# A fused attention and expert layer on eight cores: the last expert slots and the closing norm, with one diagonal on ScalarE, half of the squares on VectorE and one product on GpSimd

## The chip, the cores and the metric

The kernel runs on the eight NeuronCores of one Trainium2 chip. The cores run the same program on different tokens and exchange nothing. The metric is device time in microseconds (us) of the slowest core. An execution is made of what the profiler sees between a core's first and last instruction (its span) and a little around it.

## What is computed

One layer of a diffusion backbone on 512 latent tokens of width 1024 with 256 context tokens: a mixer (latent attention and a pooling branch, merged by gates) and then an expert layer, which is the part that matters here. Every token chooses 16 experts in each of 8 heads, so 128 of them; an expert is one row `u` and one row `v` of 1024 numbers.

```python
s_top, i_top = lax.top_k(s, PEER_TOPK)
...
g = jax.nn.softmax(best, axis=-1).astype(xc.dtype)
u = peer_u[experts]
v = peer_v[experts]
a = jax.nn.gelu(jnp.einsum('thkd,td->thk', u, xc), approximate=False) * g
return jnp.einsum('thk,thkd->td', a, v)
...
x_new = x_mid + gt_f * rmsnorm(
    peer_ffn(hf, peer_wq[layer], peer_keys[layer], peer_u[layer], peer_v[layer]),
    g_ffn_post[layer])
```

The last line is the closing norm: the experts' sum is squared and averaged over the 1024 features of a token, multiplied by the inverse root of that average and by a gain per feature, and added to `x_mid`.

## The kernel before

Each core owns 64 tokens. In the expert stage the 128 partitions are 64 tokens times two halves of the heads, so a partition has 64 choices, called slots, and `SLOTS` is 64. For each slot s four engines work in a row, with semaphores between them:

- GpSimd issues an indirect DMA that gathers one row of `experts` per partition (`u` and `v` behind each other, 2048 numbers) into one of eleven ring buffers. A buffer is free again when TensorE has used it, which the semaphore `v_used` counts.
- VectorE (`expert_dot`, line 959) multiplies the `u` half with the token's vector and sums: `dot[:, s]`, 128x1024 numbers.
- ScalarE (line 650) takes Gelu of that one column: `gel[:, s]`.
- VectorE (`expert_weight`, line 967) multiplies `fold` (two 64x64 identities above each other) by `gel` and by the softmax weight `gate`: a 128x64 diagonal in one of four buffers `diag`.
- TensorE (line 1316) multiplies the diagonal with the `v` half, in four products of 256 columns, and adds up over the slots in two banks of PSUM, 2 (the left half of the features) and 3 (the right half). The rows of `v` are stored so that the first 512 numbers are left. In full precision a product stands in the trace as two matmuls, so that a slot has eight. Between the last slots TensorE also runs products that nobody reads (line 1322, `WARM`).

The end is cut finer. The last two slots (62 and 63, `LAST` = 2) are loaded in five DMAs, issued in this order: `u` of 62, `u` of 63 (line 494), `v` of 62 (line 499, semaphore `v_last_in0`), the left and the right half of `v` of 63 (line 506, `v_side_in0` and `v_side_in1`). The order of VectorE is written out by hand: dot 62, dot 63, diagonal 62, diagonal 63 (the constant `AT_ONCE` and the loop behind it set this).

Then the closing norm. TensorE signals `acc_left` after the left products of slot 63, and `v_used` = 64 after the right ones. ScalarE loads the table for the root with an activation on a spare column (line 656), and squares and sums the left and then the right 256 columns out of PSUM (line 660, `o_sq_ready` counts 1 and 2). A squaring with a sum is two rows in the trace, the activation and the reading of its accumulator. TensorE adds the two partial sums over partitions with two products against `fold` (lines 1335 and 1337; each is a weight load and a matmul, twice). ScalarE takes the root (line 663), VectorE its reciprocal (line 1009). In the meantime VectorE has multiplied each half of the sum by the gain (`gcol_row`, line 1007, which waits for `o_sq_ready`); at last it multiplies by the reciprocal and adds `x_mid` (line 1012), half by half, and SyncE stores each half as it is ready.

Of the kernel before, what the change touches and what calls it, by code (L numbers as in the profile page):

```python
# [17 lines left out]
ALU = mybir.AluOpType  # L18
# [115 lines left out]
def build(nc, a, out):  # L134
    ctx = ExitStack()
    with ctx:
# [161 lines left out]
        idx_last = [[sb(f"idx_last{s}_{n}", [P, 1], U32) for n in range(2)] for s in range(LAST)]  # L298
        idx_side = [sb(f"idx_side{n}", [P, 1], U32) for n in range(2)]
# [36 lines left out]
        def sem(name):  # L336
            return ctx.enter_context(nc.semaphore(name))
# [47 lines left out]
        idx_last_ready, idx_side_ready = sem("idx_last_ready"), sem("idx_side_ready")  # L385
        v_last_in = [sem(f"v_last_in{n}") for n in range(LAST - 1)]
        v_side_in = [sem(f"v_side_in{n}") for n in range(2)]
        dot_ready, gelu_ready, diag_ready = sem("dot_ready"), sem("gelu_ready"), sem("diag_ready")
        acc_left = sem("acc_left")
# [44 lines left out]
        def _(pool):  # L434
# [69 lines left out]
            for side in range(2):  # L504
                at = D + side * D // 2
                g.indirect_dma_start(out=ring[(NCH + SLOTS - 1) % RING][:, at:at + D // 2], out_offset=None, in_=quarters,
                                     in_offset=bass.IndirectOffsetOnAxis(ap=idx_side[side][:, :], axis=0),
                                     ).then_inc(v_side_in[side], 16)

        @block.scalar  # L510
        def _(act):
# [134 lines left out]
            for s in range(SLOTS):  # L646
                if s in ROUTE_BEFORE:
                    gate_e(ROUTE_BEFORE.index(s))
                act.wait_ge(dot_ready, s + 1)
                f(gel[:, s:s + 1], dot[:, s:s + 1], ACT.Gelu).then_inc(gelu_ready, 1)  # L650
                if s == SLOTS - 8:
                    act.wait_ge(final_rows_done, 1)
                    f(x_mid_tok[:, :], bank(4), ACT.Copy).then_inc(final_rows_ready, 1)
                    f(gcol_row[:, :], bank(5), ACT.Copy).then_inc(final_rows_ready, 1)

            f(spare[:, 2:3], col("eps"), ACT.Sqrt)
            for side, done, n in ((0, acc_left, 1), (1, v_used, SLOTS)):
                act.wait_ge(done, n)
                w = slice(side * D // 4, (side + 1) * D // 4)
                f(y_sq.rearrange("p k t -> p (k t)")[:, w], bank(2 + side, D // 4), ACT.Square,  # L660
                  accum_out=o_ss[:, side:side + 1]).then_inc(o_sq_ready, 1)
# [4 lines left out]
        def _(dve):  # L666
# [302 lines left out]
            for s in range(SLOTS):  # L969
                if s in ROUTE_BEFORE:  # L970
# [12 lines left out]
                    if hg == HG - 1:  # L983

                        dve.wait_ge(idx_ready, 2 * HG)
                        for l in range(LAST):
                            of = SLOTS - LAST + l
                            for n in range(2):
                                v.tensor_scalar(idx_last[l][n][:, :], idx[:, of:of + 1], 2.0, float(n), ALU.mult,
                                                ALU.add).then_inc(idx_last_ready, 1)  # L990
                        for side in range(2):
# [8 lines left out]
            for s in range(SLOTS - LAST, SLOTS):  # L1000
                expert_weight(s)

            dve.wait_ge(final_rows_ready, 2)
            for side in range(2):
                dve.wait_ge(o_sq_ready, side + 1)
                w = slice(side * D // 4, (side + 1) * D // 4)
                step.add(v.tensor_tensor(gcol_row[:, w], bank(2 + side, D // 4), gcol_row[:, w], ALU.mult))
# [8 lines left out]
        def _(pe):  # L1016
# [289 lines left out]
            for s in range(SLOTS):  # L1306
                pe.wait_ge(diag_ready, s + 1)
# [25 lines left out]
            pe.wait_ge(fold_ready, 2)  # L1333
            pe.wait_ge(o_sq_ready, 1)
            mm(bank(6, 1), fold[:, :], o_ss[:, 0:1], start=True, stop=False)
            pe.wait_ge(o_sq_ready, 2)
# [112 lines left out]
```

## Time and profile before

| | us |
|---|---|
| median of three runs | 397.61 |
| lowest and highest | 396.8, 398.44 |
| the profiled execution | 395.9 |
| its span, slowest core (core 7) | 394.1 |
| spans of all cores | 392.0 to 394.1 |
| outside the span (395.9 - 394.1) | 1.8 |

From the profile's page: TensorE is busy for 66% of the span, VectorE 56%, ScalarE 18%, GpSimd 26%, and the DMA engines are at nine tenths or more in nearly every fortieth of the span but the last. Times in rows are microseconds from the start of the span unless ns stands behind them. PE is TensorE's matmuls, PEld its weight loads, DVE VectorE, ACT ScalarE, POOL GpSimd. What stands behind an arrow names the work that a wait ended with.

### The profile page before, as it was taken

The page shows a single profiled execution, that of the slowest core. Times are in us where ns is not written, and L with a number is a line of the kernel's source. Part 1 is how long each engine was busy: PE and PEld are TensorE (multiplying, and loading weights), DVE is VectorE, ACT ScalarE, POOL GpSimd, SP SyncE. Part 2 cuts the span into 40 slices and gives each one's busy share as a digit, 9 for nine tenths or more (in the row PEclk, how much of TensorE's full clock was granted, in tenths as well). Part 3 has the DMA queues.
Part 4 walks back from the last instruction along what each step waited for, and adds up shares of the span by engine and source line. Part 5 has one row for each costly group of instructions (what it writes and reads, how often), then busy time and mean ns, then how long its engine had stood idle before and what let it go on. Part 6 is the DMA issues. An engine that isn't in the chain of part 4 may idle for free.

```text
span 394.1 us, 5200 instructions; the slowest of 8 cores (392.0 to 394.1 us)
## 1 busy us (share of the span) xinstructions
PE 260.0 (66%) x2052; PEld 171.3 (43%) x2052; DVE 220.6 (56%) x551; ACT 71.4 (18%) x181; POOL 102.0 (26%) x90
## 2 busy tenths in 40 slices
PE   1997989588898773986022853556644666666994
PEld 1565778255668773874010421322212222222762
DVE  0155368735731548184289958954479544444445
ACT  3233133022401020123102101200012000000103
POOL 0000004930010000043112472284431544344300
PEclk9999799699999886899556685675555855555799
DMA  7999999999999999999999999999999999999992
GB/s 192 317 337 331 333 334 332 339 335 324 343 326 345 334 340 328 338 321 325 338 338 326 333 336 336 343 340 338 326 338 329 328 333 333 335 338 328 339 290 85
DMA packets 18652, 127.13 MB, mean 323 GB/s; under 512 B 2098, under 2 KB 2610, under 8 KB 4292
## 3 DMA queue, kind: packets, MB, share of 16 engines
q0 software_dynamic: 9520, 67.11, 50.7%
q1 hardware_dynamic: 8784, 59.25, 45.1%
q10 hardware_dynamic: 324, 0.44, 0.5%
q8 instruction: 16, 0.26, 0.3%
q14 instruction: 8, 0.07, 0.1%
HBM read 126.53 MB, written 0.26 MB: 322 GB/s over the span
## 4 chain that ended last, share of the span: by engine, by line
DMA 52%; PE 22%; DVE 16%; issue 4%; SPq 2%; POOL 1%; ACT 1%; DVEq 0%
DMA ring<-in_experts,idx 23%; DMA ring<-in_ada_rows 15%; DMA ring<-in_ada_mix 8%; DMA ring<-in_experts,idx_last 6%; PE ps L1124 5%; PE ps L1316 4%; PE ps L1067 3%; DVE ring L959 2%; POOL ring L486 1%; PE ps L1207 1%; PE ps L1021 1%; PE ps L1131 1%; PE ps L1176 1%; SPq L423 1%; PE ps L1049 1%
## 5 line engine op out<-in xcount | busy, mean ns | idle before, releaser
L1316 PE MATMUL ps<-ring,diag 128*64 128x256 f32 x512 | 102.4, 550 | 91.4 <-DVE diag L967 88.8
L486 POOL DMA_INDIRECT ring<-in_experts,idx x62 | 73.5, 1186 | 167.6 <-PE ps L1316 84.2
L959 DVE SCALAR_TENSOR_TENSOR ring<-ring,hf_tok 128x1024 f32<-128x1024 f32 x64 | 78.7, 1231 | 63.4 <-DMA ring<-in_experts,idx 60.7
L1316 PEld LDWEIGHTS ps<-ring,diag 128*64 128x64 f32 x512 | 44.5, 189 | 145.9 <-DVE diag L967 120.6
L706 DVE SCALAR_TENSOR_TENSOR ring<-ring,silu_row 128x1024 f32<-128x1024 f32 x32 | 37.9, 1220 | 25.4 <-DMA ring<-in_ada_rows 25.4
L650 ACT ACTIVATE gel<-dot 128x1 f32<-128x1 f32 x64 | 13.0, 203 | 154.6 <-DVE ring L959 153.4
L1067 PE MATMUL ps<-w_kva,x_t 128*128 128x192 f32 x96 | 19.6, 359 | 1.7 <-DVE w_kva L725 1.6
L967 DVE TENSOR_SCALAR diag<-fold,gel,gate 128x64 f32<-128x64 f32 x64 | 19.8, 309 | 0.9 <-ACT gel L650 0.8
L1067 PEld LDWEIGHTS ps<-w_kva,x_t 128*128 128x128 f32 x96 | 17.2, 208 | 4.6 <-DVE w_kva L725 2.3
L1124 PE MATMUL ps<-ring,h_own 128*64 128x128 f32 x288 | 17.5, 275 | 0.6 <-DMA ring<-in_w_gate 0.6
L1124 PEld LDWEIGHTS ps<-ring,h_own 128*64 128x64 f32 x288 | 15.6, 137 | 2.0 <-issue 1.0
L1124 PE MATMUL ps<-ring,hfd 128*64 128x128 f32 x256 | 15.2, 278 | 0.0
L1124 PEld LDWEIGHTS ps<-ring,hfd 128*64 128x64 f32 x256 | 14.2, 140 | 0.6 <-issue 0.4
L717 DVE TENSOR_TENSOR modc<-ps,cols 128x4 f32<-128x4 f32 x8 | 1.3, 162 | 19.6 <-PE ps L1059 19.6
L1049 PE MATMUL ps<-ring,silu 128*32 128x256 f32 x128 | 10.2, 445 | 2.3 <-DMA ring<-in_ada_mix 2.3
L1124 PE MATMUL ps<-ring,mrg 128*64 128x128 f32 x128 | 9.1, 310 | 1.7 <-DMA ring<-in_w_out 1.0
L1124 PEld LDWEIGHTS ps<-ring,mrg 128*64 128x64 f32 x128 | 8.6, 161 | 2.2 <-DMA ring<-in_w_out 1.3
L445 POOL COPY x_own<-x_t 128x512 f32<-128x512 f32 x1 | 0.6, 607 | 33.9 <-DMA x_t<-in_x_t 33.9
L455 POOL TENSOR_TENSOR h_in<-h_own,same 128x640 f32<-128x640 f32 x1 | 1.6, 1552 | 28.3 <-PE ps L1080 28.3
L1131 PE MATMUL ps<-ident,ones 128*128 128x128 f32 x44 | 8.8, 387 | 0.0
L471 POOL TENSOR_TENSOR gates<-gates,scale_row 128x512 f32<-128x512 f32 x1 | 1.3, 1269 | 28.9 <-ACT gates L607 28.9
L1131 PEld LDWEIGHTS ps<-ident,ones 128*128 128x128 f32 x44 | 8.5, 299 | 0.0
(232 smaller groups left out, 340.0 us busy)
## 6 DMA issues: line engine op xcount, KB each, us to landing
ring<-in_ada_rows SPq DMA_DIRECT2D x16, 1024.0 KB, 29.0
ring<-in_ada_mix SPq DMA_DIRECT2D x8, 1024.0 KB, 19.4
ring<-in_w_gate SPq DMA_DIRECT2D x8, 1024.0 KB, 29.3
ring<-in_wq SPq DMA_DIRECT2D x8, 1024.0 KB, 27.8
ring<-in_w_poolx SPq DMA_DIRECT2D x4, 1024.0 KB, 21.5
ring<-in_w_out SPq DMA_DIRECT2D x4, 1024.0 KB, 19.9
x_t<-in_x_t SPq DMA_DIRECT2D x4, 768.0 KB, 20.0
ring<-in_uq SPq DMA_DIRECT2D x2, 768.0 KB, 32.9
```

What stands on the lines that cost most here:

```text
L423: sp.dma_start(x_t[:, 2 * b:2 * b + 2, :].rearrange("p k t -> p (k t)"), a["x_t"][b]).then_inc(x_in[b], 16)
L486: g.indirect_dma_start(out=ring[at % RING][:, :], out_offset=None, in_=a["experts"], in_offset=bass.IndirectOffsetOnAxis(ap=idx[:, s:s + 1 ...
L650: f(gel[:, s:s + 1], dot[:, s:s + 1], ACT.Gelu).then_inc(gelu_ready, 1)
L706: ins = v.scalar_tensor_tensor(out=rows[:, n, :], in0=rows[:, n, :], scalar=1.0, in1=silu_row[:, :], op0=ALU.mult, op1=ALU.mult, accum_out ...
L959: v.scalar_tensor_tensor(out=u, in0=u, scalar=1.0, in1=hf_tok[:, :], op0=ALU.mult, op1=ALU.mult, accum_out=dot[:, s:s + 1]).then_inc(dot_r ...
L967: v.tensor_scalar(diag[s % 4][:, :], fold[:, 0:OWN], gel[:, s:s + 1], gate[:, s // TOPK, s % TOPK:s % TOPK + 1], ALU.mult, ALU.mult).then_ ...
L1021: ins = mm(dst, weights(k), moving(k), start=(k == 0), stop=(k == n - 1))
L1049: ins = mm(ps[q, 5 + k % 2, 0:2 * P], silu[:, j, :], w[:, j, :], start=(j < 4), stop=(j >= 4), tile_position=(0, q.start))
L1067: mm(ps[:, 2 + t // 2, (t % 2) * KV_W:(t % 2 + 1) * KV_W], x_t[:, k, t * P:(t + 1) * P], w_kva[:, k, int(t >= LT), :], start=(k == 0 and t ...
L1124: ins = mm(ps[half * OWN:(half + 1) * OWN, bank_n, at:at + P], tokens(k), w[:, k, half * P:(half + 1) * P], start=(k == 0), stop=(k == KC ...
L1131: mm(bank(0, P), ones[:, :], ident[:, :], start=True, stop=True)
L1316: ins = mm(ps[half * OWN:(half + 1) * OWN, 2 + side, 0:D // 4], diag[s % 4][:, :], rows[:, at:at + D // 4], start=(s == 0), stop=(s == SLO ...
```

## The change

Five things are different, all of them at the end but one.

1. **Diagonal 62 is made by ScalarE.** A new tile `gated_fold` holds `fold` times the softmax weight of slot 62. VectorE computes it once, when the last routing is done (in the pass for slot 32). Right behind the Gelu of slot 62 ScalarE multiplies it by `gel` (a Copy with a scale), and TensorE waits for `act_diag_ready` in place of `diag_ready` for this slot. VectorE makes only diagonal 63.
2. **The left squares are made by VectorE from a copy.** When `acc_left` comes, VectorE copies bank 2 (128x256) into the new tile `left_sum` in SBUF, and then multiplies the copy with itself and sums. TensorE's first product of the norm waits for `left_sq_ready`. ScalarE squares the right half only.
3. **The left product with the gain is made by GpSimd**, from `left_sum`, as soon as that is copied (`left_copied`). It is the last instruction of GpSimd.
4. VectorE's own product with the gain is the right half only, and its reciprocal waits for GpSimd's `left_gain_ready` too.
5. `o_sq_ready` counts to 1 only.

```diff
@@ -296,6 +296,8 @@
         sel = sb("sel", [P, 2, TOPK])
         x_mid_tok = y_tok
         idx_last = [[sb(f"idx_last{s}_{n}", [P, 1], U32) for n in range(2)] for s in range(LAST)]
+        gated_fold = sb("gated_fold", [P, OWN])
+        left_sum = sb("left_sum", [P, D // 4])
         idx_side = [sb(f"idx_side{n}", [P, 1], U32) for n in range(2)]
         gcol_row = sb("gcol_row", [P, D // 2])
         gcol_diag = Region(START)("gcol_diag", [P, KC, P])
@@ -383,9 +385,11 @@
         q_t_ready, sc_done, sc_copied = sem("q_t_ready"), sem("sc_done"), sem("sc_copied")
         logits_ready, gate_exp, idx_ready = sem("logits_ready"), sem("gate_exp"), sem("idx_ready")
         idx_last_ready, idx_side_ready = sem("idx_last_ready"), sem("idx_side_ready")
+        gated_fold_ready, act_diag_ready, left_gain_ready = map(sem, ("gated_fold_ready", "act_diag_ready", "left_gain_ready"))
...
+        left_copied, left_sq_ready = sem("left_copied"), sem("left_sq_ready")
         acc_left = sem("acc_left")
         o_sq_ready, o_sum_done, o_std_ready, out_ready, out_stored = map(
             sem, ("o_sq_ready", "o_sum_done", "o_std_ready", "out_ready", "out_stored"))
@@ -506,6 +510,9 @@
                 g.indirect_dma_start(out=ring[(NCH + SLOTS - 1) % RING][:, at:at + D // 2], out_offset=None, in_=quarters,
                                      in_offset=bass.IndirectOffsetOnAxis(ap=idx_side[side][:, :], axis=0),
                                      ).then_inc(v_side_in[side], 16)
+            pool.wait_ge(final_rows_ready, 2)
+            pool.wait_ge(left_copied, 1)
+            g.tensor_tensor(gcol_row[:, 0:D // 4], left_sum[:, :], gcol_row[:, 0:D // 4], ALU.mult).then_inc(left_gain_ready, 1)
 
         @block.scalar
         def _(act):
@@ -648,17 +655,20 @@
                     gate_e(ROUTE_BEFORE.index(s))
                 act.wait_ge(dot_ready, s + 1)
                 f(gel[:, s:s + 1], dot[:, s:s + 1], ACT.Gelu).then_inc(gelu_ready, 1)
+                if s == SLOTS - 2:
+                    act.wait_ge(gelu_ready, s + 1)
+                    act.wait_ge(gated_fold_ready, 1)
+                    act.wait_ge(v_used, s - 3)
+                    f(diag[s % 4][:, :], gated_fold[:, :], ACT.Copy, scale=gel[:, s:s + 1]).then_inc(act_diag_ready, 1)
                 if s == SLOTS - 8:
                     act.wait_ge(final_rows_done, 1)
                     f(x_mid_tok[:, :], bank(4), ACT.Copy).then_inc(final_rows_ready, 1)
                     f(gcol_row[:, :], bank(5), ACT.Copy).then_inc(final_rows_ready, 1)
 
             f(spare[:, 2:3], col("eps"), ACT.Sqrt)
-            for side, done, n in ((0, acc_left, 1), (1, v_used, SLOTS)):
-                act.wait_ge(done, n)
-                w = slice(side * D // 4, (side + 1) * D // 4)
-                f(y_sq.rearrange("p k t -> p (k t)")[:, w], bank(2 + side, D // 4), ACT.Square,
-                  accum_out=o_ss[:, side:side + 1]).then_inc(o_sq_ready, 1)
+            act.wait_ge(v_used, SLOTS)
+            f(y_sq.rearrange("p k t -> p (k t)")[:, D // 4:], bank(3, D // 4), ACT.Square,
+              accum_out=o_ss[:, 1:2]).then_inc(o_sq_ready, 1)
             act.wait_ge(o_sum_done, 1)
             f(o_std[:, :], bank(6, 1), ACT.Sqrt, scale=1.0 / D, bias=col("eps")).then_inc(o_std_ready, 1)
 
@@ -988,6 +998,9 @@
                             for n in range(2):
                                 v.tensor_scalar(idx_last[l][n][:, :], idx[:, of:of + 1], 2.0, float(n), ALU.mult,
                                                 ALU.add).then_inc(idx_last_ready, 1)
+                        of = SLOTS - 2
+                        v.tensor_scalar(gated_fold[:, :], fold[:, 0:OWN], gate[:, of // TOPK, of % TOPK:of % TOPK + 1],
+                                        None, ALU.mult).then_inc(gated_fold_ready, 1)
                         for side in range(2):
                             v.tensor_scalar(idx_side[side][:, :], idx[:, SLOTS - 1:SLOTS], 4.0, 2.0 + side, ALU.mult,
                                             ALU.add).then_inc(idx_side_ready, 1)
@@ -997,14 +1010,18 @@
                     expert_weight(s - 1)
                 if AT_ONCE <= s < SLOTS - LAST:
                     expert_weight(s)
-            for s in range(SLOTS - LAST, SLOTS):
-                expert_weight(s)
-
+            expert_weight(SLOTS - 1)
+
+            dve.wait_ge(acc_left, 1)
+            v.tensor_copy(left_sum[:, :], bank(2, D // 4)).then_inc(left_copied, 1)
+            dve.wait_ge(left_copied, 1)
+            v.scalar_tensor_tensor(out=y_sq.rearrange("p k t -> p (k t)")[:, 0:D // 4], in0=left_sum[:, :], scalar=1.0, in1=left_sum[:, :], op0=ALU.mult,
+                                   op1=ALU.mult, accum_out=o_ss[:, 0:1]).then_inc(left_sq_ready, 1)
             dve.wait_ge(final_rows_ready, 2)
-            for side in range(2):
-                dve.wait_ge(o_sq_ready, side + 1)
-                w = slice(side * D // 4, (side + 1) * D // 4)
-                step.add(v.tensor_tensor(gcol_row[:, w], bank(2 + side, D // 4), gcol_row[:, w], ALU.mult))
+            dve.wait_ge(o_sq_ready, 1)
+            w = slice(D // 4, D // 2)
+            step.add(v.tensor_tensor(gcol_row[:, w], bank(3, D // 4), gcol_row[:, w], ALU.mult))
+            dve.wait_ge(left_gain_ready, 1)
             dve.wait_ge(o_std_ready, 1)
             step.link(v.reciprocal(o_rs[:, :], o_std[:, :]))
             for n in range(2):
@@ -1304,7 +1321,10 @@
 
 
             for s in range(SLOTS):
-                pe.wait_ge(diag_ready, s + 1)
+                if s == SLOTS - 2:
+                    pe.wait_ge(act_diag_ready, 1)
+                else:
+                    pe.wait_ge(diag_ready, min(s + 1, SLOTS - 1))
                 if SLOTS - LAST <= s < SLOTS - 1:
                     pe.wait_ge(v_last_in[s - SLOTS + LAST], 16)
                 rows = ring[(NCH + s) % RING][:, D:2 * D]
@@ -1331,9 +1351,9 @@
                                  start=True, stop=True, tile_position=(0, half * OWN))
                     ins.then_inc(final_rows_done, 1)
             pe.wait_ge(fold_ready, 2)
+            pe.wait_ge(left_sq_ready, 1)
+            mm(bank(6, 1), fold[:, :], o_ss[:, 0:1], start=True, stop=False)
             pe.wait_ge(o_sq_ready, 1)
-            mm(bank(6, 1), fold[:, :], o_ss[:, 0:1], start=True, stop=False)
-            pe.wait_ge(o_sq_ready, 2)
             mm(bank(6, 1), fold[:, :], o_ss[:, 1:2], start=False, stop=True).then_inc(o_sum_done, 1)
 
 
```

On ScalarE, before, from the copies for the end to the root. `gel<-dot` is the Gelu of a slot, x7 the slots 57 to 63:

```order
L654 ACTIVATE gcol_row<-ps 128x512
L650 ACTIVATE gel<-dot 128x1 [waits dot_ready] x7
L656 ACT_TABLE_LOAD
L656 ACTIVATE spare<-cols 128x1
L660 ACTIVATE y_sq,o_ss<-ps 128x256 [waits acc_left]
L660 ACTIVATE y_sq,o_ss<-ps 128x256 [waits v_used]
L663 ACTIVATE o_std<-ps,cols 128x1 [waits o_sum_done]
```

The same stretch now:

```order
L666 ACTIVATE gcol_row<-ps 128x512
L657 ACTIVATE gel<-dot 128x1 [waits dot_ready] x6
L662 ACTIVATE diag_92<-gated_fold,gel 128x64 [waits v_used,gated_fold_ready,gelu_ready]
L657 ACTIVATE gel<-dot 128x1 [waits dot_ready]
L668 ACT_TABLE_LOAD
L668 ACTIVATE spare<-cols 128x1
L670 ACTIVATE y_sq,o_ss<-ps 128x256 [waits v_used]
L673 ACTIVATE o_std<-ps,cols 128x1 [waits o_sum_done]
```

A Copy that makes `diag` has come between the Gelus of 62 and 63, and the first of the two squarings is gone.

On VectorE, before, from dot 62 on. `ring_179` and `ring_180` are the buffers of slots 62 and 63, `diag_92` and `diag_93` their diagonals:

```order
L959 SCALAR_TENSOR_TENSOR ring_179,dot<-ring_179,hf_tok 128x1024 [waits rows_in7]
L959 SCALAR_TENSOR_TENSOR ring_180,dot<-ring_180,hf_tok 128x1024 [waits rows_in8]
L967 TENSOR_SCALAR diag_92<-fold,gel,gate 128x64 [waits v_used,gelu_ready]
L967 TENSOR_SCALAR diag_93<-fold,gel,gate 128x64 [waits v_used,gelu_ready]
L1007 TENSOR_TENSOR gcol_row<-ps,gcol_row 128x256 [waits o_sq_ready,final_rows_ready]
L1007 TENSOR_TENSOR gcol_row<-ps,gcol_row 128x256 [waits o_sq_ready]
L1009 RECIPROCAL o_rs<-o_std 128x1 [waits o_std_ready]
L1012 SCALAR_TENSOR_TENSOR y_tok<-gcol_row,o_rs,y_tok 128x256 [waits dve_step]
L1012 SCALAR_TENSOR_TENSOR y_tok<-gcol_row,o_rs,y_tok 128x256
```

Now, where `ring_181` and `ring_182` are the same two buffers:

```order
L969 SCALAR_TENSOR_TENSOR ring_181,dot<-ring_181,hf_tok 128x1024 [waits rows_in7]
L969 SCALAR_TENSOR_TENSOR ring_182,dot<-ring_182,hf_tok 128x1024 [waits rows_in8]
L977 TENSOR_SCALAR diag_93<-fold,gel,gate 128x64 [waits v_used,gelu_ready]
L1016 COPY left_sum<-ps 128x256 [waits acc_left]
L1018 SCALAR_TENSOR_TENSOR y_sq,o_ss<-left_sum 128x256 [waits left_copied]
L1023 TENSOR_TENSOR gcol_row<-ps,gcol_row 128x256 [waits o_sq_ready,final_rows_ready]
L1026 RECIPROCAL o_rs<-o_std 128x1 [waits o_std_ready,left_gain_ready]
L1029 SCALAR_TENSOR_TENSOR y_tok<-gcol_row,o_rs,y_tok 128x256 [waits dve_step]
L1029 SCALAR_TENSOR_TENSOR y_tok<-gcol_row,o_rs,y_tok 128x256
```

One diagonal has gone; a copy of the left sum and its squares have come ahead of the product with the gain, of which one half is left.

On TensorE, before, from slot 62 to the sums of the norm:

```order
L1316 MATMUL ps<-ring_179,diag_92 64x256 [waits v_last_in0,diag_ready]
L1316 MATMUL ps<-ring_179,diag_92 64x256 x3
L1316 MATMUL ps<-ring_180,diag_93 64x256 [waits v_side_in0,diag_ready]
L1316 MATMUL ps<-ring_180,diag_93 64x256
L1316 MATMUL ps<-ring_180,diag_93 64x256 [waits v_side_in1]
L1316 MATMUL ps<-ring_180,diag_93 64x256
L1335 MATMUL ps<-o_ss,fold 128x1 [waits o_sq_ready,fold_ready]
L1337 MATMUL ps<-o_ss,fold 128x1 [waits o_sq_ready]
```

Now:

```order
L1336 MATMUL ps<-ring_181,diag_92 64x256 [waits v_last_in0,act_diag_ready]
L1336 MATMUL ps<-ring_181,diag_92 64x256 x3
L1336 MATMUL ps<-ring_182,diag_93 64x256 [waits v_side_in0,diag_ready]
L1336 MATMUL ps<-ring_182,diag_93 64x256
L1336 MATMUL ps<-ring_182,diag_93 64x256 [waits v_side_in1]
L1336 MATMUL ps<-ring_182,diag_93 64x256
L1355 MATMUL ps<-o_ss,fold 128x1 [waits left_sq_ready,fold_ready]
L1357 MATMUL ps<-o_ss,fold 128x1 [waits o_sq_ready]
```

No product moves. The first product of slot 62 still waits for `v_last_in0` and now for ScalarE's diagonal, and the first product of the norm waits for VectorE's squares.

## Rows read from the trace of the kernel before

**Rows 1.** Spans of the cores: span and mean granted clock, core 7 and core 1.

```profile
core 1: 392.0 us, clock 0.777
...
core 7: 394.1 us, clock 0.765
```

**Rows 2.** Chain that ended last, core 7, from 350 us: start, duration, what.

```profile
361.34 23.46 DMA ring<-in_experts,idx_last
...
387.57 1.54 PE ps L1316 x12
...
389.13 0.48 ACT y_sq L660 x2
```

**Rows 3.** Timeline of core 7, the end: start, duration, engine, line, what.

```profile
385.72 0.94 PE L1322 MATMUL ps<-ident,ones 128*128 128x128 f32 x6
...
386.09 0.20 ACT L650 ACTIVATE gel<-dot 128x1 f32<-128x1 f32 x1 [1.79 <-DVE ring L959]
...
387.21 0.67 DVE L967 TENSOR_SCALAR diag<-fold,gel,gate 128x64 f32<-128x64 f32 x2
...
387.57 1.95 PE L1316 MATMUL ps<-ring,diag 128*64 128x256 f32 x16 [0.92 <-DVE diag L967]
...
389.56 0.38 ACT L660 ACTIVATE y_sq<-ps 128x256 f32<-128x256 f32 x1
...
389.72 0.30 PEld L1335 LDWEIGHTS ps<-o_ss,fold 128*128 128x128 f32 x2 [0.66 <-issue]
...
389.85 0.20 ACT L660 ACTIVATION_READ_ACCUMULATOR y_sq<-ps 128x1 f32 x1
390.09 0.30 PEld L1337 LDWEIGHTS ps<-o_ss,fold 128*128 128x128 f32 x2
...
390.81 0.17 DVE L1009 RECIPROCAL o_rs<-o_std 128x1 f32<-128x1 f32 x1 [0.31 <-ACT o_std L663]
```

**Rows 4.** Core 7: DMAs of v 62 and right v 63, issue and time to landing.

```profile
363.79 1.69 POOL L499 DMA_INDIRECT ring<-in_experts,idx_last  x1 [0.27 <-issue]
...
366.97 1.58 POOL L506 DMA_INDIRECT ring<-in_experts,idx_side  x1 [0.27 <-issue]
```

```profile
ring<-in_experts,idx_last POOLq DMA_INDIRECT x1, 23.5
```

```profile
ring<-in_experts,idx_side POOLq DMA_INDIRECT x1, 21.6
```

**Rows 5.** Core 1: issue and landing of v 62, and TensorE's start on slot 62.

```profile
361.59 1.66 POOL L499 DMA_INDIRECT ring<-in_experts,idx_last  x1 [0.27 <-issue]
```

```profile
ring<-in_experts,idx_last POOLq DMA_INDIRECT x1, 23.7
```

```profile
385.43 1.95 PE L1316 MATMUL ps<-ring,diag 128*64 128x256 f32 x16 [1.04 <-DMA ring<-in_experts,idx_last]
```

**Rows 6.** Groups by form: busy us, mean ns, idle before and its releasers.

```profile
L1012 DVE SCALAR_TENSOR_TENSOR y_tok<-gcol_row,o_rs,y_tok 128x256 f32<-128x256 f32 x2 | 0.9, 482 | 0.0
...
L803 DVE COPY qr<-ps 128x256 f32<-128x256 f32 x1 | 0.4, 424 | 1.3 <-PE ps L1136 1.3
```

```profile
L479 POOL TENSOR_TENSOR gcol_diag<-ident,gcol_ffn 128x1024 f32<-128x1024 f32 x1 | 1.9, 1902 | 0.0
...
L471 POOL TENSOR_TENSOR gates<-gates,scale_row 128x512 f32<-128x512 f32 x1 | 1.3, 1269 | 28.9 <-ACT gates L607 28.9
```

**Rows 7.** Timeline: VectorE and GpSimd at the same time, 73 and 81 us.

```profile
73.47 0.41 DVE L786 TENSOR_TENSOR krd<-rot_a,rot_b 128x256 f32<-128x256 f32 x1
73.55 1.46 POOL L461 TENSOR_TENSOR h_pool<-h_pool,h_in 128x512 f32<-128x512 f32 x1
```

```profile
81.51 1.27 POOL L461 TENSOR_TENSOR h_pool<-h_pool,h_in 128x512 f32<-128x512 f32 x1
81.72 1.35 DVE L801 TENSOR_TENSOR qr_tok<-qr_tok,qr_swap 128x256 f32<-128x256 f32 x1
```

**Rows 8.** Groups by form, 300 us to the end: the dots and their wait.

```profile
L959 DVE SCALAR_TENSOR_TENSOR ring<-ring,hf_tok 128x1024 f32<-128x1024 f32 x32 | 39.2, 1226 | 40.5 <-DMA ring<-in_experts,idx 38.2 <-issue 2.1 <-DMA ring<-in_experts,idx_last 0.2
```

## The prediction

> **What bounds the kernel now.** I read the spans of the cores first, because the metric is the slowest core. Core 7 takes 394.1 us and core 1 takes 392.0 us at about the same clock [rows 1]. So all terms below are worked out on core 7, and core 1 serves as a second case.
>
> Then I read the chain that ended last, since a change at the end of a program is worth what it takes off that chain. Its last long piece is a transfer: from 361.34 us a gather of the last slots is waited for, 23.46 us. Only behind it do short pieces of the engines follow [rows 2]. Nothing in the change makes that transfer shorter, or moves its issue. So the most there is to win lies in the last seven microseconds.
>
> The timeline shows these [rows 3]. Let s be the moment at which TensorE begins slot 62, 387.57 us. Its 16 matmuls of the last two slots run without a gap for 1.95 us, to s + 1.95. The left sum is complete at s + 1.54 [rows 2]. ScalarE's right square begins at 389.56 = s + 1.99, that is 0.04 us after the last matmul, and its accumulator is read by 390.05. TensorE's second product of the norm begins at 390.09 = s + 2.52, and the reciprocal at 390.81 = s + 3.24. Note that ScalarE's two squarings cost nothing in a row: the left one begins at 389.13, right behind the left sum, and the right one begins as soon as the right sum is there. What sets the end is thus s, then the right half, then the norm's small steps.
>
> **Diagonal 62 on ScalarE.** Before, VectorE made both diagonals behind dot 63, from 387.21 on, 0.67 us for the two, and TensorE had sat idle for 0.92 us [rows 3]. The Gelu of slot 62 had ended at 386.29 long before. The Copy on ScalarE (128x64) is not in the trace; between its Gelu of one column (0.20) and a pass over 256 columns (0.38) lies 0.25 us [rows 3]. So the diagonal is ready at 386.29 + 0.04 + 0.25 = 386.6 us. TensorE is done with its filler products at 385.72 + 0.94 = 386.66 us. If nothing else were waited for, s would fall by 0.9 us.
>
> But slot 62 also needs its `v` rows. They were issued at 363.79 and landed 23.5 us later, at 387.29 us, give or take 0.05 by the rounding [rows 4]. Core 1 shows what stands between a landing and TensorE: the same DMA was issued at 361.59 and landed 23.7 us later, at 385.29, and TensorE began at 385.43, released by that very DMA and not by the diagonal [rows 5]. That is 0.14 us. So on core 7 s becomes 387.29 + 0.14 = 387.43 us, and the gain is 0.15 us (bounds 0.05 and 0.25), not 0.9. On core 1 it is nothing. The right half of slot 63 was issued at 366.97 and landed 21.6 us later, at 388.57; with 0.14 us on top it can be used from 388.71, and TensorE wants it at s + 1.46 = 388.89, so it is hidden by 0.2 us. Diagonal 63 is ready at 387.88 as before and is wanted at s + 0.98 = 388.41.
>
> On ScalarE the Copy is done by 386.6, and the Gelu of slot 63 waits for dot 63 until 387.3, so it isn't moved.
>
> **Left squares on VectorE.** In terms of the new s: the left sum is complete at s + 1.54. The copy out of PSUM takes 0.42 us, the time of the one copy of that size [rows 6], so it ends at s + 1.98. The squaring reads two inputs of 256 columns, as the last step of the kernel does in 0.48 us [rows 6]; with 0.03 us ahead of it, it ends at s + 2.49. TensorE's first product of the norm starts 0.04 us later (a diagonal's release took that) to 0.12 us later (before, it began at 389.72, while the left accumulator had been read by 389.13 + 0.48 = 389.61). So it starts at s + 2.53 to 2.61. Its two weight loads take 0.30 us from the start of the first to the end of the second [rows 3], and loads overlap, so the second product can start within 0.3 us of the first; I take 0.23: at s + 2.76 to 2.84. The right half, on ScalarE, is ready for it at s + 2.52 as before. **The left path has become the later one, by 0.24 to 0.32 us.** I take 0.28. VectorE before it is free from 387.88 us, so nothing hides or delays the copy.
>
> **Left product on GpSimd, right product on VectorE.** Before, VectorE did both products from 389.71 on and was done ahead of the reciprocal; they were off the path, and to move one gains nothing. The new wait of the reciprocal for GpSimd's product is the only thing that can cost. The reciprocal would start at s + 3.24 + 0.28 = s + 3.52. GpSimd may begin at s + 2.05. A product over 512 columns took it 1.27 us and one over 1024 took 1.90 [rows 6]: for 256 columns that is 0.64 us if it scales, 0.95 us on the line through both; I take 0.8. It is delayed by VectorE's squaring, which has begun just before (next part), to about s + 2.5, so it ends at s + 3.1 to 3.45: just in time. If it took 1.27 us, 0.25 us would be added. Behind the waiting reciprocal stand only the two last steps and SyncE's two stores.
>
> **The extra step at slot 32** (`gated_fold`, 128x64, some 0.3 us as a diagonal takes) is hidden: behind it VectorE waited for gathers for 38.2 us in 32 dots [rows 8]. Without that cover it would cost 0.3.
>
> **Sum:** -0.15 (diagonal) + 0.28 (left squares) + 0 (products) + 0 (slot 32) = +0.13 us, bounds -0.0 and +0.5. The profiled execution is 395.9 us, so 396.0. It is 1.7 us below the median of the three runs shown, 397.61, which carry the same last steps behind a longer or shorter stream of gathers; on the median I add the same and forecast 397.7 us.
>
> **Rival 1: the landing of `v` 62 does not hold TensorE.** If the recorded landing is late against the semaphore, or if the gathers come in differently, TensorE begins slot 62 at 386.7. Diagonal 63 (387.88, so 387.92) then holds its left half, and the right half's landing (388.71) its right one, so that the last matmul ends at 389.2 instead of 389.52. The right square ends at 389.73; the left path, with the left sum at 388.44, is there by 389.66 to 389.74. The second product starts at 389.77 instead of 390.09: a gain of 0.3 us, 397.3 us. Core 1's row speaks against it [rows 5].
>
> **Rival 2, slower: GpSimd gets to SBUF ahead of the squaring.** The trace shows what happens when the two engines read SBUF together. At 81.51 GpSimd began a product of 1.27 us; VectorE's two-input product, begun at 81.72, took 1.35 us instead of 0.41, and ended 0.29 us after GpSimd did. At 73.47 VectorE was first, took 0.41 us, and GpSimd's product was the one that was stretched, from 1.27 to 1.46 us [rows 7]. So the first one in goes through and the other waits for its end. In the new kernel both wait for the same semaphore, `left_copied`. VectorE begins 0.03 us after its own instruction, and GpSimd, at 73.55, began about 0.08 us after its last one had ended; the point from which the rival decides is thus a lead of some 0.05 us. If GpSimd is first, it holds SBUF from s + 2.05 to s + 2.7 (0.64 us) or s + 3.0 (0.95), the squaring ends 0.36 us later (0.48, less the 0.12 by which 0.29 is below 0.41), and the second product starts at s + 3.3 to 3.6, 0.8 to 1.1 us later than before. Less 0.15 for the diagonal that is +0.65 to +0.95: 398.4 us.
>
> The Trainium skill states this as a rule in "SBUF — State Buffer", section "SBUF: two separate sides": the port pair that VectorE and GpSimd share is an exclusive lock, held for the whole instruction by whichever began first, and a VectorE instruction with two inputs in SBUF contends for it with a GpSimd one that reads SBUF. By that rule, the trace agrees: 1.35 us against 0.41 at the two places. It speaks against putting GpSimd's product beside the squaring at all, since one of them must wait.
>
> **Rival 3: the change acts outside the end.** It adds one VectorE step at slot 32 and two tiles; if that shifted the stream of gathers, the end would move by more than all terms above, either way. The spans of the eight cores differ by 2.1 us at the same program [rows 1], which is the size such a shift has. Nothing in the order of the gathers changes.
>
> **How the numbers follow.** Forecast as worked out, 0.60. Rival 1, 0.18. Rival 2, 0.15. Rival 3, 0.07, of which 0.03 faster and 0.04 slower by over 2 us. What a measurement of this kernel can tell from no change is about 0.5%, 2 us. The forecast and the first two rivals all lie within it, so "within 0.5%" has 0.93. For the range I take -0.3 (rival 1) to +0.8 (middle of rival 2) around the median before, and the spread of the runs shown, 0.8 us to either side: 396.5 to 399.0 us.
>
> **What would show each step.** In the new profile TensorE's first matmul of slot 62 should be released by the `idx_last` DMA and not by an engine, some 0.15 us (relative to dot 63) earlier. ScalarE's Copy should take 0.2 to 0.3 us. The second product of the norm should start about s + 2.8 and be held by VectorE's squaring. GpSimd's product should run over the squaring, with 0.48 us for the squaring if VectorE is first, and 0.9 us or more if not. The reciprocal should be at s + 3.5 and wait for the root. The prediction is wrong if s moves by more than 0.3 us, if the reciprocal waits for GpSimd, or if the time moves by more than 2 us.

## The result and the profile after

| | us |
|---|---|
| kernel before, median of 29 runs | 396.12 |
| changed kernel, median of 29 runs | 398.54 (396.96 to 401.82) |
| ratio of the two, 95% interval | 1.0063 (1.0047 to 1.0078) |
| profiled execution of the changed kernel | 398.2, span 396.4 (core 4) |

The change costs 0.63%, that is 2.5 us (1.9 to 3.1). The median before of three runs that stood at hand, 397.61, was 1.5 us above that of 29 runs. So the forecast of 397.7 was one of +0.1 us, and on the median of 29 runs it would have read 396.2.

The slowest core is now core 4. The chain that ended last, of the changed kernel, from the gather of `v` 62 to the first product of the norm, and its last piece (start, duration, what; to be held against [rows 2]):

```profile
365.37 22.11 DMA ring<-in_experts,idx_last
387.48 0.14 issue
387.62 1.53 PE ps L1336 x12
389.15 0.02 issue
389.17 0.43 DVE left_sum L1016
389.61 0.02 issue
389.63 0.44 DVE y_sq L1018 x2
390.07 0.14 issue
390.21 0.35 PE ps L1355 x2
...
391.87 0.39 DVEq L136
```

Three things are to be seen. The transfer is now followed by TensorE itself, 0.14 us after the landing. From 387.62 on the chain goes through VectorE's copy and squares, no longer through ScalarE. And nothing in it looks like two microseconds: its last piece ends at 392.26 us, 4.1 us before the end of the span. In the kernel before the last piece (391.49, 0.40 us) ended 2.2 us before it.

The timeline of the same core, from ScalarE's Gelu of slot 62 on:

```profile
386.51 0.20 ACT L657 ACTIVATE gel<-dot 128x1 f32<-128x1 f32 x1 [1.52 <-DVE ring L969]
386.74 0.35 ACT L662 ACTIVATE diag<-gated_fold,gel 128x64 f32<-128x64 f32 x1
...
387.62 1.95 PE L1336 MATMUL ps<-ring,diag 128*64 128x256 f32 x16 [0.28 <-DMA ring<-in_experts,idx_last]
...
389.17 0.42 DVE L1016 COPY left_sum<-ps 128x256 f32<-128x256 f32 x1 [0.96 <-PE ps L1336]
389.60 0.38 ACT L670 ACTIVATE y_sq<-ps 128x256 f32<-128x256 f32 x1 [0.23 <-PE ps L1336]
389.63 0.43 DVE L1018 SCALAR_TENSOR_TENSOR y_sq<-left_sum 128x256 f32<-128x256 f32 x1
389.74 0.90 POOL L515 TENSOR_TENSOR gcol_row<-left_sum,gcol_row 128x256 f32<-128x256 f32 x1 [19.90 <-DVE left_sum L1016]
...
390.39 0.30 PEld L1357 LDWEIGHTS ps<-o_ss,fold 128*128 128x128 f32 x2
...
391.18 0.16 DVE L1026 RECIPROCAL o_rs<-o_std 128x1 f32<-128x1 f32 x1 [0.58 <-ACT o_std L673]
391.38 0.88 DVE L1029 SCALAR_TENSOR_TENSOR y_tok<-gcol_row,o_rs,y_tok 128x256 f32<-128x256 f32 x2
391.90 0.82 SPq L434 DMA_DIRECT2D out<-y_tok  x2
```

Count from the begin of slot 62, s. The second product of the norm starts at s + 2.77 (2.52 before) and the reciprocal at s + 3.56 (3.24 before, [rows 3]). The stores are issued from s + 4.28. The span ends at 396.4, s + 8.78. In the kernel before the same points are s + 3.95 and 394.1 = s + 6.53. So of 2.25 us that are lost behind slot 62, 0.33 lie ahead of the store and **1.9 us lie behind it**: from the first store's issue to the end it took 2.6 us before and 4.5 us now. That holds on every core: 2.57 to 2.71 us before, 4.49 to 4.58 now.

What SyncE waited for, in the kernel before from 388 us (us in total, times, longest). Line 136 (`with ctx:`) encloses the whole program; the rows that bear it here stand for what comes behind an engine's last own line:

```profile
SPq L136 <- DMA out<-y_tok: 1.4, 1, 1.4
SPq L136 <- PEq L136: 0.2, 1, 0.2
```

And in the changed kernel:

```profile
SPq L136 <- PEq L136: 2.1, 1, 2.1
SPq L136 <- DMA out<-y_tok: 1.4, 1, 1.4
```

The stores take 1.4 us as before. What grew is SyncE's wait for another engine at the end, from 0.2 to 2.1 us. The record names TensorE's queue, but TensorE had done its last product 5.6 us before the end. The engine whose last instruction moved is GpSimd: from 366.97 + 1.58 = 368.55 us [rows 4] to 389.74 + 0.90 = 390.64. From there to the end of the span it is 5.76 us. On all eight cores this number lies between 5.75 and 5.83, while the other engines' last instructions of the kernel before ended closer to the end of the span (TensorE's 3.6 us ahead of it, ScalarE's 3.3, VectorE's 2.2).

This gives the theory, T: between GpSimd's last instruction and the end of a core's span lie at least some 5.8 us; before, they were over long before the stores were. Its rival, R: one of the other parts of the change makes the loss.

### The profile page after: what moved, and what is told of

It reads as the page before. It is cut to its first block, busy times and chain, and to the rows that moved or that the text cites. A ratio compares the mean times of both kernels' runs of the same rounds, so it can differ in the third digit from the quotient of the medians.

```text
span 396.4 us, 5204 instructions; the slowest of 8 cores (394.6 to 396.4 us)
## 1 busy us (share of the span) xinstructions
PE 259.0 (65%) x2052; PEld 170.1 (43%) x2052; DVE 220.6 (56%) x553; ACT 71.4 (18%) x180; POOL 101.3 (26%) x91
## 4 chain that ended last, share of the span: by engine, by line
DMA 52%; PE 22%; DVE 16%; issue 4%; SPq 2%; POOL 1%; ACT 1%; DVEq 0%
DMA ring<-in_experts,idx 24%; DMA ring<-in_ada_rows 14%; DMA ring<-in_ada_mix 9%; DMA ring<-in_experts,idx_last 6%; PE ps L1336 5%; PE ps L1141 5%; PE ps L1084 2%; SPq L430 2%; DVE ring L969 2%; PE ps L1224 1%; PE ps L1038 1%; PE ps L1193 1%; PE ps L1148 1%; PE ps L1237 1%; DVE pick L899 1%
## 5 line engine op out<-in xcount | busy, mean ns | idle before, releaser
L1336 PE MATMUL ps<-ring,diag 128*64 128x256 f32 x512 | 103.8, 558 | 89.9 <-DVE diag L977 89.3
L490 POOL DMA_INDIRECT ring<-in_experts,idx x62 | 72.3, 1166 | 166.1 <-PE ps L1336 89.3
L1336 PEld LDWEIGHTS ps<-ring,diag 128*64 128x64 f32 x512 | 45.7, 193 | 144.8 <-DVE diag L977 119.8
L1084 PE MATMUL ps<-w_kva,x_t 128*128 128x192 f32 x96 | 18.4, 344 | 1.3 <-DVE w_kva L735 1.3
L1084 PEld LDWEIGHTS ps<-w_kva,x_t 128*128 128x128 f32 x96 | 16.4, 199 | 3.7 <-issue 2.4
L545 ACT ACTIVATE mod_row<-ps 128x256 f32<-128x256 f32 x8 | 3.1, 384 | 29.8 <-PE ps L1066 29.8
L1066 PEld LDWEIGHTS ps<-ring,silu 128*32 128x32 f32 x128 | 3.5, 117 | 10.4 <-DMA ring<-in_ada_mix 8.4
```

The lines of the kernel that those rows point to most:

```text
L490: g.indirect_dma_start(out=ring[at % RING][:, :], out_offset=None, in_=a["experts"], in_offset=bass.IndirectOffsetOnAxis(ap=idx[:, s:s + 1 ...
L1066: ins = mm(ps[q, 5 + k % 2, 0:2 * P], silu[:, j, :], w[:, j, :], start=(j < 4), stop=(j >= 4), tile_position=(0, q.start))
L1084: mm(ps[:, 2 + t // 2, (t % 2) * KV_W:(t % 2 + 1) * KV_W], x_t[:, k, t * P:(t + 1) * P], w_kva[:, k, int(t >= LT), :], start=(k == 0 and t ...
L1336: ins = mm(ps[half * OWN:(half + 1) * OWN, 2 + side, 0:D // 4], diag[s % 4][:, :], rows[:, at:at + D // 4], start=(s == 0), stop=(s == SLO ...
```

## The experiments

**The changed kernel without GpSimd's product** (e1).

```diff
-            pool.wait_ge(final_rows_ready, 2)
-            pool.wait_ge(left_copied, 1)
-            g.tensor_tensor(gcol_row[:, 0:D // 4], left_sum[:, :], gcol_row[:, 0:D // 4], ALU.mult).then_inc(left_gain_ready, 1)
...
+            step.add(v.tensor_tensor(gcol_row[:, 0:D // 4], left_sum[:, :], gcol_row[:, 0:D // 4], ALU.mult))
             dve.wait_ge(o_sq_ready, 1)
...
-            dve.wait_ge(left_gain_ready, 1)
```

> The changed kernel with one thing undone: the left product with the gain is made by VectorE out of left_sum, behind its squares, and GpSimd ends with its last gather again. Theory T (GpSimd's end): in the changed kernel the span of every core ends 5.8 us after GpSimd's last instruction, and SyncE waits 2.1 us more at the end; with GpSimd done at about 369 us this is hidden, and a core's span ends about 2.6 us after its first store is issued, as before (4.5 in the changed kernel). Time about 1.9 us below the changed kernel and 0.1 to 0.4 above the kernel before: 396.3 to 396.5 where before has 396.1. Rival R (the other parts cost it: the diagonal on ScalarE, the left squares on VectorE): the time stays at about 398.5 and the stretch behind the first store at 4.5 us.

Measured: ratio to before 0.9999 (0.9981 to 1.0017), medians 396.37 and 396.21. The loss is gone. From the first store to the end it is 2.57 to 2.81 us on the eight cores. R falls, for the diagonal and the squares are still where the change put them; GpSimd's product and the wait of the reciprocal for it are what is gone.

**A step of GpSimd that nobody waits for, added to the kernel before** (e2), at three moments.

```diff
+        tail_mark = sb("tail_mark", [P, 8])
...
+            pool.wait_ge(o_sq_ready, 2)
+            g.memset(tail_mark[:, :], 0.0)
```

The first waits for the right squares, as above. The second has `acc_left, 1` in its wait, the third `v_used, SLOTS - 4`.

> The kernel before with one thing added: behind its gathers GpSimd waits for the second o_sq_ready and sets 8 columns of a tile that nobody reads to zero. Nobody waits for it. Theory T: GpSimd's last instruction ends about 0.2 us after ScalarE's right squares, 2.9 us after TensorE began slot 62, and the span ends 5.8 us later, 2.0 us above the kernel before. Rival R: a step that nobody waits for changes nothing, 0.0 us.

> The same step, waiting for acc_left: it ends about 0.25 us after the left sum, 1.8 us after TensorE began slot 62. Theory T: the span ends 5.8 us later, 7.6 us after the begin of slot 62 where the kernel before has 6.5, so +1.0 to +1.1 us, half of what the mark behind the squares cost (+2.0 measured); 3.6 us from the first store to the end. A fixed cost would be +2.0 again.

> The kernel before with GpSimd setting 8 columns of an unread tile to zero behind its gathers, when v_used has reached 60, that is some 5 us before TensorE begins slot 62. Theory T (from GpSimd's last instruction to the end of the span at least 5.8 us): it ends near 383 us, 5.8 us later is 389 us, ahead of the stores' end at 394, so nothing is added: 0.0 us to the kernel before, and 2.6 us from the first store to the end. If it were not the moment of GpSimd's last instruction but any compute step behind its gathers that costs, the time is 2 us above before.

The three steps in their timelines, each on the slowest core. After the squares:

```profile
390.46 0.10 POOL L511 MEMSET tail_mark<- 128x8 f32 x1 [21.64 <-ACT y_sq L663]
```

After the left sum:

```profile
389.83 0.11 POOL L511 MEMSET tail_mark<- 128x8 f32 x1 [19.77 <-PE ps L1319]
```

Early:

```profile
380.88 0.10 POOL L511 MEMSET tail_mark<- 128x8 f32 x1 [11.57 <-PE ps L1319]
```

| | mark ends at | span ends | between | first store to end | SyncE's wait at the end | ratio to before |
|---|---|---|---|---|---|---|
| after the squares | 390.56 | 396.3 | 5.7 | 4.4 | 2.0 | 1.0049 (1.0030 to 1.0068) |
| after the left sum | 389.94 | 395.7 | 5.8 | 3.5 | 1.0 | 1.0009 (0.9993 to 1.0025) |
| early | 380.98 | 394.3 | 13.3 | 2.65 | 0.2 | 1.0003 (0.9985 to 1.0020) |

An instruction of 0.1 us that nobody waits for costs 1.9 us (1.2 to 2.7) at the end of the program, and nothing that can be told from zero when it comes 10 us earlier. The middle one shows a slope and not a step: in its trace 0.9 us is lost on every core (3.48 to 3.57 us from store to end, 2.6 before). Its timed ratio, +0.35 us, is less than the 1.0 us expected, but its interval reaches to +1.0 us; so the slope rests on the traces and not on the times. On the 24 core records of the changed kernel and the two late marks the distance to the end of the span is 5.73 to 5.83 us, whatever the last instruction is. TensorE's program is the same in these kernels as before, which rules out as the cause the queue that the record names.

**The product behind the squares** (e6).

```diff
-            pool.wait_ge(left_copied, 1)
+            pool.wait_ge(left_sq_ready, 1)
```

> The changed kernel with GpSimd's product waiting for left_sq_ready in place of left_copied, so that it doesn't run beside VectorE's squares. Theory T: GpSimd starts 0.3 to 0.4 us later; if its product was stretched by the squares it is shorter, 0.65 to 0.75 instead of 0.90 us, and ends 0.2 us later, otherwise 0.35 us later; the span end moves by the same, +0.2 to +0.35 us. The reciprocal is at most 0.1 us later. Rival R: no change at all, as long as the reciprocal isn't held.

The timeline of this kernel, slowest core:

```profile
389.76 0.42 DVE L1018 SCALAR_TENSOR_TENSOR y_sq<-left_sum 128x256 f32<-128x256 f32 x1
...
390.35 0.72 POOL L515 TENSOR_TENSOR gcol_row<-left_sum,gcol_row 128x256 f32<-128x256 f32 x1 [22.14 <-DVE y_sq L1018]
```

Alone, GpSimd's product takes 0.72 us; beside the squares it took 0.90, while the squares took 0.43 beside it and 0.42 alone. VectorE was first by 0.11 us, and it was GpSimd's product that got longer, by 0.18 us. The Trainium skill has a rule for this in "SBUF — State Buffer", section "SBUF: two separate sides": the pair of ports that the two engines share is an exclusive lock, held for the whole instruction by the one that starts first. The trace agrees on which of the two waits. The size is smaller than if nothing at all overlapped: the squares still ran for 0.32 us when GpSimd's product began (389.63 + 0.43 - 389.74), so 0.14 us of them (0.32 less 0.18) did not hold the product up. The product now ends at s + 3.32 (slot 62 begins at 387.75 here) and not at s + 3.02, and from the first store to the end it takes 4.87 us and not 4.50: the end follows GpSimd, as T says (0.30 us for the product, where 0.2 had been expected for one that was stretched). The ratio, 1.0051 (1.0035 to 1.0068), can't tell 0.3 us from none.

**The diagonal alone** (e3): the kernel before with the first part of the change.

```diff
+                if s == SLOTS - 2:
+                    act.wait_ge(gelu_ready, s + 1)
+                    act.wait_ge(gated_fold_ready, 1)
+                    act.wait_ge(v_used, s - 3)
+                    f(diag[s % 4][:, :], gated_fold[:, :], ACT.Copy, scale=gel[:, s:s + 1]).then_inc(act_diag_ready, 1)
...
-            for s in range(SLOTS - LAST, SLOTS):
-                expert_weight(s)
+            expert_weight(SLOTS - 1)
...
-                pe.wait_ge(diag_ready, s + 1)
+                if s == SLOTS - 2:
+                    pe.wait_ge(act_diag_ready, 1)
+                else:
+                    pe.wait_ge(diag_ready, min(s + 1, SLOTS - 1))
```

> The kernel before with the first part of the change alone: diagonal 62 by ScalarE from gated_fold. The forecast's term: TensorE begins slot 62 when v of 62 lands and not behind dot 63, 0.05 to 0.25 us earlier on most cores, and all behind it follows; time 0.1 to 0.3 us below before, not to be told from no change. Theory T asks for no more than that. Rival R, where the diagonal carries the loss: slower by 1 us or more.

Its timeline, slowest core:

```profile
386.14 0.35 ACT L657 ACTIVATE diag<-gated_fold,gel 128x64 f32<-128x64 f32 x1
...
387.14 0.20 ACT L652 ACTIVATE gel<-dot 128x1 f32<-128x1 f32 x1 [0.65 <-DVE ring L966]
...
387.18 1.95 PE L1328 MATMUL ps<-ring,diag 128*64 128x256 f32 x16 [1.51 <-DMA ring<-in_experts,idx_last]
```

The diagonal is there at 386.49; TensorE waits for the transfer until 387.18. The last matmul ends at 389.13, 1.79 us after the Gelu of slot 63; before, it was 2.00 us on seven of eight cores. In this kernel it is 1.79 to 1.97 us on seven cores, so 0.03 to 0.2 us are won. The eighth, core 5, has 2.71, and there it is TensorE's clock: after 2.00 us without work ahead of slot 61, the granted clock fell to 0.50 (1.2 GHz) and stayed there from 385.0 to 387.5. The filler products took 1.65 us and not 0.94, and the 16 matmuls 2.42 us and not 1.95. One core of the extra step alone (2.78 us, core 3 of e5) shows the same without the diagonal on ScalarE. Timed, the kernel came out at 0.9977 (0.9960 to 0.9994), 0.9 us below before and more than its trace accounts for. That asked for a control.

**VectorE's extra step alone** (e5), and both kernels a second time, side by side (e7).

```diff
+                        of = SLOTS - 2
+                        v.tensor_scalar(gated_fold[:, :], fold[:, 0:OWN], gate[:, of // TOPK, of % TOPK:of % TOPK + 1],
+                                        None, ALU.mult).then_inc(gated_fold_ready, 1)
```

> The kernel before with VectorE's extra step at slot 32 alone: gated_fold is computed and nobody reads it. The forecast: hidden, 0.0 us. Rival 3 (the step or the added tile shifts the stream of gathers): a change of 0.5 us or more either way, which would also explain why the diagonal alone came out 0.9 us below before while its trace shows TensorE at most 0.2 us earlier.

> The kernel with the diagonal alone, a second time, beside the one with the extra VectorE step alone, on one chip. If the diagonal is worth what the trace of its first run shows (the last matmul at most 0.2 us nearer to the Gelu of slot 63, less where the halves of slot 63 land late), the two kernels lie within 0.3 us of each other and of before. If it is worth the 0.9 us of its first timing, it is 0.7 us or more below the step alone.

> The kernel with the extra VectorE step alone, a second time. It came out 0.7 us below before, with an interval that ends at 0.0. If that was scatter, it is now within 0.4 us of before; if the step or the added tile shifts the gathers, it is 0.7 us below again.

| | first time | second time |
|---|---|---|
| diagonal on ScalarE | 0.9977 (0.9960 to 0.9994) | 0.9992 (0.9972 to 1.0012) |
| extra step alone | 0.9983 (0.9968 to 0.9999) | 0.9989 (0.9970 to 1.0008) |

Side by side the two medians are 396.00 and 396.05 us. That agrees with what the trace shows for the diagonal, at most 0.2 us, and speaks against the 0.9 us of the first time; intervals of 0.8 us to either side can't show 0.2. The step at slot 32 shows no cost. Whether the step or the added tile brings a few tenths by itself (both kernels lie a little below before, both times) is not settled by these intervals.

**The squares alone** (e4): the kernel before with VectorE's copy, squares and both products.

```diff
-            for side, done, n in ((0, acc_left, 1), (1, v_used, SLOTS)):
-                act.wait_ge(done, n)
...
+            act.wait_ge(v_used, SLOTS)
...
+            dve.wait_ge(acc_left, 1)
+            v.tensor_copy(left_sum[:, :], bank(2, D // 4)).then_inc(left_copied, 1)
+            dve.wait_ge(left_copied, 1)
+            v.scalar_tensor_tensor(out=y_sq.rearrange("p k t -> p (k t)")[:, 0:D // 4], in0=left_sum[:, :], scalar=1.0, in1=left_sum[:, :], op0=ALU.mult,
+                                   op1=ALU.mult, accum_out=o_ss[:, 0:1]).then_inc(left_sq_ready, 1)
...
+            step.add(v.tensor_tensor(gcol_row[:, 0:D // 4], left_sum[:, :], gcol_row[:, 0:D // 4], ALU.mult))
```

> The kernel before with the second part of the change alone: VectorE copies the left sum, squares it out of the copy, and makes both products with the gain; both diagonals stay on VectorE. The forecast's term: the second product of the norm begins 2.76 to 2.84 us after slot 62 (2.52 before), the reciprocal 0.27 us later than before, +0.25 to +0.3 us. If the left squares on ScalarE had held the right ones, it would be a gain of up to 0.4 us.

Its timeline, slowest core:

```profile
388.08 1.95 PE L1321 MATMUL ps<-ring,diag 128*64 128x256 f32 x16 [0.73 <-DVE diag L967]
389.64 0.42 DVE L1004 COPY left_sum<-ps 128x256 f32<-128x256 f32 x1 [1.26 <-PE ps L1321]
390.10 0.42 DVE L1006 SCALAR_TENSOR_TENSOR y_sq<-left_sum 128x256 f32<-128x256 f32 x1
...
390.86 0.30 PEld L1342 LDWEIGHTS ps<-o_ss,fold 128*128 128x128 f32 x2
391.58 0.16 DVE L1014 RECIPROCAL o_rs<-o_std 128x1 f32<-128x1 f32 x1 [0.38 <-ACT o_std L663]
```

The second product starts at s + 2.78 and the reciprocal at s + 3.50, on all eight cores within 0.02 us: 0.27 us later than before. The ratio is 1.0004 (0.9983 to 1.0025), which allows that and can't show it. Two first runs (diagonal, step) had intervals just below 1, and neither held up the second time, so no version is shown to be faster than the kernel before.

## Why the prediction was right in its range and wrong in its sum

**What bounds the kernel.** The reading held: the chain's last long piece is still the gather of the last slots.

**The diagonal.** The term was -0.15 us, and the reason was that `v` of slot 62 lands only just before VectorE would have been ready. The size and the reason held on most cores. On six of eight cores of the changed kernel TensorE begins slot 62 released by that DMA. On core 4 it landed at 365.37 + 22.11 = 387.48 and TensorE began 0.14 us later, the distance read from core 1 [rows 5]. The last matmul comes 1.49 to 1.98 us after the Gelu of slot 63 on seven of the eight cores (2.00 on seven cores before; the median over all eight is 1.86, a gain of 0.14 us). On core 6 it comes 2.93 us after. What held it there is TensorE's own clock, a term that the prediction doesn't have:

```profile
382.88 1.71 PE L1336 MATMUL ps<-ring,diag 128*64 128x256 f32 x8 [1.77 <-DVE diag L977]
...
384.52 1.65 PE L1342 MATMUL ps<-ident,ones 128*128 128x128 f32 x6
...
386.10 2.18 PE L1336 MATMUL ps<-ring,diag 128*64 128x256 f32 x16
```

After 1.77 us without work the granted clock was 0.60 on average from 382.9 to 384.5 and 0.50 (1.2 GHz) from there to 386.1. So six filler products took 1.65 us, where core 4 took 0.94 at 1.00 (2.4 GHz), and slot 62 began behind them and not at the landing of its `v` (363.59 + 21.4 = 385.0). The Copy takes 0.35 us and not the 0.25 taken between two rows; it is hidden either way. Rival 1, that the landing doesn't hold TensorE, fails on six cores. It came about on core 3, where slot 62 began right behind the filler products at full clock and the last matmul came at 1.49 us, and on core 6, where the low clock turned it into a loss.

**The left squares.** The term was +0.28 us, with the second product at s + 2.76 to 2.84 and the reciprocal at s + 3.52. The rows have s + 2.77 or 2.78 on the six cores on which the 16 matmuls take 1.95 us (2.92 and 3.02 where they take 2.08 and 2.18), and without GpSimd's product (e1, e4) the reciprocal at s + 3.50. In the changed kernel it is s + 3.56: the added wait comes with 0.06 us more, although GpSimd's product had ended 0.5 us earlier (390.64 against 391.18).

**GpSimd first at SBUF (rival 2).** It did not come about: VectorE was ahead by 0.11 us, more than the 0.05 that the prediction gave it.

**The step that failed** is the one on the left product: "The new wait of the reciprocal for GpSimd's product is the only thing that can cost", and with it "Behind the waiting reciprocal stand only the two last steps and SyncE's two stores." In the sum the term is "0 (products)". The product itself was sized well (0.8 us assumed, 0.72 alone, 0.90 beside the squares), and the reciprocal did not wait for it. But the cost was not looked for at the end of GpSimd's own program. GpSimd had been done at 368.55 us, 25.5 us before the end, and the change made it one of the last engines to finish. On core 4 its last instruction ends at 390.64 and the span 5.76 us later, at 396.4; the stores alone would have ended it at 391.90 + 2.6 = 394.5, so that they cover 3.9 of the 5.8 us. The rest is 1.9 us, shown by taking the product away (e1) and by adding a step that nobody waits for to the kernel before (e2).

So the sum should have been -0.14 (diagonal) + 0.33 (squares and added wait) + 1.9 (GpSimd's end) = +2.1 us, where 2.5 (1.9 to 3.1) was measured. The forecast said +0.1 with bounds of 0.0 and +0.5, and gave "within 0.5%" a chance of 0.93 and a loss of over 2 us 0.04, and that only for rival 3's reason; the ratio of 1.0063 is such a loss, and the prediction's own sign of being wrong, "if the time moves by more than 2 us", came true. That the time of 398.54 us lies in the range of 396.5 to 399.0 all the same is luck: the range was built around a median of three runs that lay 1.5 us high, and rival 2, which didn't come about, had widened it upward. (The terms named for its upper end add up to 397.61 + 0.8 + 0.8 = 399.2 and not to 399.0, which changes nothing.) Rival 3, a shift in the stream of gathers, is not what happened: e1 and e5 carry the same step at slot 32 and show no loss.

## What to carry to other kernels

Before giving a small step to an engine that has long been done, ask what the program waits for after that engine's last instruction: here a step of 0.1 us on GpSimd that nobody waited for cost 1.9 us, and cost nothing when it ended 13.3 us before the end. By the 5.8 us of the other traces it should be free from there on, an estimate that no run between the two has tested. When a gap opens behind the last store, look in the waits at the end of the program for the engine whose last instruction moved; the name in the record (TensorE's queue) was not the cause. And a step taken off an engine gains only if that engine held the end: ScalarE's second squaring had begun 0.04 us after the last matmul, so taking the first one off it could bring nothing.

## What the runs showed of the hardware

- From GpSimd's last instruction to the end of a core's span it took 5.73 to 5.84 us in all 32 core records in which that instruction came late (the changed kernel, the product behind the squares, the two late marks), with a memset of 0.1 us as with a product of 0.9 us. What happens in that time the trace doesn't name, and no experiment here takes it apart. In all these kernels GpSimd had issued gathers before, and whether the time belongs to them is open.
- A two-input step of VectorE and one of GpSimd that both read SBUF did not overlap freely: 0.90 us against 0.72 for GpSimd's when VectorE's, of 0.43 us, began 0.11 us earlier.
- TensorE's granted clock fell to 0.50 in the last slots on a core where it had been without work for 1.77 us (changed kernel, core 6) and on one where it was 2.00 us (diagonal alone, core 5); six filler products then took 1.65 us and not 0.94. A gap of 2.15 us ahead of slot 62 on another core (the extra step alone, second time, core 4) went by at 1.00 (2.4 GHz).
- A second semaphore in a wait of VectorE, long satisfied, came with 0.06 us more ahead of the reciprocal (s + 3.56 against 3.50).
